# A mixture-of-experts encoder on one core: the first expert's rows are found by counted ranks, and its first 12 weight units are multiplied in one fp32 pass beside the choice for all experts

## The diff under test

- Expert 0's rows no longer come from the list of all experts. Its column of the softmax is turned into a row, VectorE counts for each token how many tokens stand ahead of it (larger, or equal and earlier), partly inside the mixer's last tiles and partly behind the last softmax; the rank becomes a one-hot 128x128 tile for each token tile, and 8 small matmuls give the list of tokens and weights. The gather for expert 0 is issued at the end of the mixer.
- The choice for all experts stays as it was, in 16 rounds on VectorE, and now runs beside expert 0's units. Its lists are turned just ahead of unit 11, and joined behind the split of unit 13.
- The first 12 units of expert 0 (gate 0, up 0, gate 1) are not split: TensorE multiplies the raw fp32 weights with the turned fp32 rows, one fp32 matmul in place of three fp32r ones.
- The first 3 units are loaded at the mixer's end, into space that the mixer has done with; units 3 to 8 wait for the gather, where before all 9 were issued when the mixer was done.
- The last tile's rows h are scaled on ScalarE and multiplied by the gain on GpSimd, and stored behind the 3 loads. The softmax is made in three parts instead of two. Expert 0 is a body of its own ahead of the loop.

```diff
+C_TOKEN = 904
+N_CONST = 912
+NATIVE, OPENING, XG_FIRST = 12, 3, 19456
+AREA_FIRST = 8 * KC * SEQ
...
-        SOFT = (slice(0, NT - 2), slice(NT - 2, NT))
+        SOFT = (slice(0, 4), slice(4, 6), slice(6, NT))
+        row = out[:, 0:4, :].rearrange("p a e -> p (a e)")
+        first_list = proj[1][:, 256:258]
...
             for t in range(NT):
                 sp.wait_ge(mid_taken, NT + t + 1)
                 sp.dma_start(x_mid[t * P:(t + 1) * P, :], x_t[:, t, :]).then_inc(x_stored, 16)
+                if t == NT - 1:
+                    sp.wait_ge(x_stored, 16 * NT)
+                    sp.wait_ge(h_normed, 2 * OPENING)
+                    sp.wait_ge(mid_squared, NT + 2 * OPENING)
+                    sp.wait_ge(routed, 2 * OPENING)
+                    for k in range(OPENING):
+                        load_raw(sp, 0, k, opening[k])
                 sp.wait_ge(h_normed, t + 1)
                 sp.dma_start(h_mid[t * P:(t + 1) * P, :], h2[:, t % 4]).then_inc(h_stored[t % 4], 16)
...
+            pool.wait_ge(row_in, 32)
+            pool.wait_ge(h_normed, NT - 1)
+            pool.wait_ge(row_scaled, 1)
+            nc.gpsimd.tensor_tensor(h2[:, (NT - 1) % 4], h2[:, (NT - 1) % 4], gain_row[:], ALU.mult).then_inc(h_normed, 1)
+            for s in h_stored:
+                pool.wait_ge(s, 16 * (NT // 4))
+            pool.wait_ge(first_listed, 1)
+            pool.indirect_dma_start(xg[:], None, h_mid, bass.IndirectOffsetOnAxis(ap=first_token[:, 0:1], axis=0)
+                                    ).then_inc(gathered, 16)
...
+                if t == 4:
+                    exp_of(0)
+                    nc.scalar.activation(small[:, 2, 0:1], cst[:, C_ONE:C_ONE + 1], ACT.Sqrt)
                 if t == NT - 2:
-                    exp_of(0)
+                    exp_of(1)
...
-            exp_of(1)
+            exp_of(2)
+            act.wait_ge(h_stored[(NT - 1) % 4], 16)
+            nc.scalar.activation(h2[:, (NT - 1) % 4], x_t[:, NT - 1, :], ACT.Copy, scale=stat[:, 4, NT - 1:NT]
+                                 ).then_inc(row_scaled, 1)
...
+            steps = itertools.count(1)
+
+            def count(t, first, end, op, slot, mask=None):
+
+                n = next(steps)
+                if n > 2:
+                    dve.wait_ge(counted, n - 2)
+                to = seen[n % 2][:, 0:end - first]
+                if mask is None:
+                    ins = nc.vector.tensor_scalar(to, row[:, first:end], logit[:, t, 0:1], 0.0, op, ALU.add,
+                                                  accum_out=counts[:, t, slot:slot + 1])
+                else:
+                    ins = nc.vector.scalar_tensor_tensor(out=to, in0=row[:, first:end], scalar=logit[:, t, 0:1], in1=mask,
+                                                         op0=op, op1=ALU.mult, accum_out=counts[:, t, slot:slot + 1])
+                ins.then_inc(counted, 1)
+
+            def count_own(t):
+
+                count(t, t * P, (t + 1) * P, ALU.is_equal, 2, cst[:, C_AFTER:C_AFTER + P])
+
+            def count_early(t):
+
+                count(t, t * P, HALF, ALU.is_gt, 0)
+                if t:
+                    count(t, 0, t * P, ALU.is_ge, 1)
+                count_own(t)
+
             for t in range(NT):
                 take_mid(2, t)
+                if t == 4:
+                    chain.link(nc.vector.memset(counts, 0.0))
+                    nc.vector.tensor_copy(pairs[:, :, 0], cst[:, C_TOKEN:C_TOKEN + NT])
+                    dve.wait_ge(routed, 4)
+                    scale_logits(0, 4)
+                    shift_logits(0)
+                    share_of_sum(0)
+                    dve.wait_ge(softmaxed, 1)
+                    dve.wait_ge(rows_turned, 1)
+                    for t2 in range(2):
+                        count_early(t2)
                 if t == NT - 2:
                     dve.wait_ge(routed, NT - 2)
-                    scale_logits(0, NT - 2)
-                    shift_logits(0)
+                    scale_logits(4, 2)
+                    shift_logits(1)
                 for g, (first, end) in enumerate(MID_GROUPS):
                     if end == t + 1:
                         root_of(g)
+                        if t == NT - 2:
+                            share_of_sum(1)
                         for t2 in range(first, end):
                             if t2 < NT - 1:
                                 norm_mid(t2)
+                if t == 5:
+                    for t2 in range(2, 4):
+                        count_early(t2)
                 if t == NT - 2:
-                    share_of_sum(0)
+                    dve.wait_ge(softmaxed, 2)
+                    for t2 in range(4, 6):
+                        count(t2, 0, HALF, ALU.is_ge, 1)
             for t in (NT - 2, NT - 1):
                 dve.wait_ge(routed, t + 1)
                 scale_logits(t, 1)
-            shift_logits(1)
-            share_of_sum(1)
-            norm_mid(NT - 1)
+            shift_logits(2)
+            share_of_sum(2)
+            dve.wait_ge(softmaxed, 3)
+            nc.vector.tensor_copy(pairs[:, :, 1], logit[:, :, 0])
+            dve.wait_ge(rows_turned, 2)
+            for t in range(4):
+                count(t, HALF, SEQ, ALU.is_gt, 3)
+            for t in range(4, NT):
+                count(t, t * P if t != 4 else HALF, SEQ, ALU.is_gt, 0)
+                count_own(t)
+            count(5, HALF, 5 * P, ALU.is_ge, 3)
+            for t in (6, 7):
+                count(t, 0, t * P, ALU.is_ge, 1)
+            dve.wait_ge(counted, next(steps) - 1)
+            chain.link(nc.vector.tensor_reduce(rank, counts, AX_X, ALU.add))
+            for t in range(NT):
+                nc.vector.tensor_scalar(places[:, t, :], ramp[:], rank[:, t:t + 1], 1.0, ALU.subtract,
+                                        ALU.is_equal).then_inc(placed, 1)
+            dve.wait_ge(listed, 1)
+            nc.vector.tensor_copy(first_token[:], first_list[:, 0:1]).then_inc(first_listed, 1)
+            nc.vector.tensor_copy(first_weight[:], first_list[:, 1:2])
 
...
             def route(t, c):
                 if (t, c) == (NT - 1, 0):
-                    pe.wait_ge(mid_taken, NT + 5)
+                    pe.wait_ge(mid_taken, NT + 7)
...
+
+            def turn_row(tiles):
+
+                for t in tiles:
+                    last = nc.tensor.transpose(row[:, t * P:(t + 1) * P], logit[:, t, 0:1].to_broadcast([P, P]), ident)
+                last.then_inc(rows_turned, 1)
...
+                        if t == 5:
+                            pe.wait_ge(softmaxed, 1)
+                            turn_row(range(4))
...
-            turn_shares(1, (4, 5))
-            pe.wait_ge(softmaxed, 2)
-            turn_shares(1, (6, 7)).then_inc(work_done, 1)
+            pe.wait_ge(softmaxed, 3)
+            turn_row(range(4, NT))
+            turn_shares(1, range(4, NT)).then_inc(work_done, 1)
+            for _ in range(14):
+                nc.tensor.matmul(proj[0][:, 128:256], ident, ident, start=True, stop=True)
+            for t in range(NT):
+                pe.wait_ge(placed, t + 1)
+                last = nc.tensor.matmul(first_list, places[:, t, :], pairs[:, t, :], start=t == 0, stop=t == NT - 1)
+            last.then_inc(listed, 1)
...
+    def native(e, k):
+        return isinstance(e, int) and e == 0 and k < NATIVE
+
+    def splits_to(e, k):
+        return UNITS * e + k + 1 - NATIVE
...
+        left = [early_sb[r][0:ROWS, 0:SEQ // 2] for r in range(2)]
+        xT_full = early_sb[2][:].rearrange("p (c n) -> p c n", c=KC)
...
+        X_LOW_AFTER, ACT_AFTER, LISTS_AT = 4, 14, 11
...
-            with eng.Fori(0, EXPERTS - 1) as e:
+            body(0, False)
+            with eng.Fori(1, EXPERTS - 1) as e:
                 body(e, False)
             body(EXPERTS - 1, True)
...
-            for k in range(RAW):
-                load(0, k)
+            sp.wait_ge(gathered, 16)
+            for k in range(OPENING, RAW):
+                load_raw(sp, 0, k, raw[k])
...
-                    load(e + (k + RAW) // UNITS, (k + RAW) % UNITS)
+                    if native(e, k):
+                        sp.wait_ge(unit_done, PARTS + k + 1)
+                    else:
+                        sp.wait_ge(w_split, splits_to(e, k))
+                    load_raw(sp, e + (k + RAW) // UNITS, (k + RAW) % UNITS, raw[k % RAW])
...
-                act.wait_ge(unit_done, n + 1)
+                if not native(e, k - PARTS):
+                    act.wait_ge(unit_done, n + 1)
...
-            for k in range(AHEAD):
-                split_high(0, k)
-            act.wait_ge(chosen, 1)
-            nc.scalar.activation(pair[0:SECOND, 0, :], top[0:SECOND, :], ACT.Copy)
-            nc.scalar.activation(pair[SECOND:ROWS, 0, :], top[SECOND:ROWS, ::-1], ACT.Copy).then_inc(chosen, 1)
+            for u in range(2):
+                act.wait_ge(x_turned, u + 1)
+                nc.scalar.activation(xT_full[:, 4 * u:4 * u + 4, :], turn[u][:], ACT.Copy).then_inc(x_full, 1)
```

(176 more changed lines are left out.)

92 lines of the change are left out of this document (43 added, 49 removed).

## The program it belongs to

```python
def _expert_choice_moe(h, w_router, w_gate, w_up, w_down):
    b, s, d = h.shape
    capacity = EC_CAPACITY_FACTOR * s // N_EXPERTS
    affinity = jax.nn.softmax((h @ w_router).astype(jnp.float32), axis=-1)
    gate, idx = lax.top_k(jnp.swapaxes(affinity, 1, 2), capacity)
    xg = jax.vmap(lambda hb, ib: hb[ib])(h, idx)
    act = jax.nn.silu(jnp.einsum('becd,edf->becf', xg, w_gate)) * jnp.einsum('becd,edf->becf', xg, w_up)
    y = jnp.einsum('becf,efd->becd', act, w_down) * gate[..., None].astype(h.dtype)
    return jax.vmap(lambda ib, yb: jnp.zeros((s, d), yb.dtype).at[ib.reshape(-1)].add(yb.reshape(-1, d)))(idx, y)
```

## Baseline

| what | value |
| --- | --- |
| median of 3 runs | 2770.03 us (2769.93 to 2770.79) |
| profiled execution, its own time | 2769.89 us |
| its span | 2767.5 us |
| PE busy | 2706.8 us (98%) |
| DVE busy | 1911.7 us (69%) |
| ACT busy | 1621.2 us (59%) |
| POOL busy | 222.1 us (8%) |
| HBM traffic | 249 GB/s over the span |

### Its profile

How to read it: one execution, slowest core, us unless ns; L and a number is a source line. 1 busy time by engine, 2 the same in 40 slices (tenths; PEclk the granted TensorE clock), 3 DMA queues, 4 the chain that set the end, 5 groups by cost and what they waited for, 6 DMA issues and landing times.

```text
span 2767.5 us, 37177 instructions
## 1 busy us (share of the span) xinstructions
PE 2706.8 (98%) x13686; PEld 2334.2 (84%) x13686; DVE 1911.7 (69%) x1945; ACT 1621.2 (59%) x1499; POOL 222.1 (8%) x246
## 2 busy tenths in 40 slices
PE   9999999999999999949999999999999999999997
PEld 8888888888888888848888888888888888888886
DVE  6524426355464224368889888988888888989888
ACT  7233234343452322326877777777777777877776
POOL 0011010100111111000000000000000000000010
PEclk9999999999999999979999999999999999999999
DMA  4123252422534433358999999999999999999997
GB/s 125 49 100 74 64 102 54 82 76 62 99 61 126 97 98 124 114 220 320 389 377 378 384 383 382 375 386 380 382 375 392 373 382 380 390 372 383 379 391 294
DMA packets 253908, 689.98 MB, mean 249 GB/s; under 512 B 18460, under 2 KB 75932, under 8 KB 253824
## 3 DMA queue, kind: packets, MB, share of 16 engines
q1 hardware_dynamic: 227408, 619.91, 60.0%
q0 software_dynamic: 26416, 68.90, 11.1%
HBM read 634.22 MB, written 54.53 MB: 249 GB/s over the span
## 4 chain that ended last, share of the span: by engine, by line
PE 53%; DVE 3%; ACT 0%; issue 0%; DMA 0%; POOL 0%; POOLq 0%; DVEq 0%; ACTq 0%
PE e_gate_ps L2309 17%; PE e_up_ps L2309 17%; PE e_y_ps L2283 17%; PE e_turn L2238 1%; DVE e_part L2071 1%; PE e_turn L2220 0%; DVE e_top_at L2087 0%; DVE e_top L2083 0%; DVE e_silu L2089 0%; DVE e_act L2089 0%; DMA e_xg<-h_mid,e_token_next 0%; DVE e_raw L2125 0%; DVE e_early L2125 0%; ACT e_part L1983 0%; DVE e_xg L2174 0%
## 5 line engine op out<-in xcount | busy, mean ns | idle before, releaser
L2071 DVE TENSOR_TENSOR e_part<-e_raw,e_part 128x2048 fp32r<-128x2048 f32 (+2 forms) x576 | 1196.7, 2111 | 174.5 <-ACT e_part L1983 171.2
L1983 ACT ACTIVATE e_part<-e_raw 128x2048 fp32r<-128x2048 f32 (+2 forms) x576 | 1008.7, 1773 | 305.3 <-PE e_y_ps L2283 166.3
L105 PE MATMUL m_proj<-m_hT,m_w_part 128*128 128x512 f32 (+1 forms) x2280 | 536.9, 393 | 1.8 <-ACT m_stage L624 1.8
L105 PEld LDWEIGHTS m_proj<-m_hT,m_w_part 128*128 128x128 f32 (+1 forms) x2280 | 425.5, 187 | 91.5 <-issue 2.2
L2309 PE MATMUL e_gate_ps<-e_part,e_xgT 128*128 128x512 f32 (+1 forms) x2304 | 494.0, 372 | 0.3 <-ACT e_xgT L1988 0.3
L2283 PE MATMUL e_y_ps<-e_part,e_actT 128*128 128x512 f32 x2088 | 492.5, 392 | 1.0 <-DVE e_actT L2141 1.0
L2309 PE MATMUL e_up_ps<-e_part,e_xgT 128*128 128x512 f32 (+1 forms) x2304 | 489.4, 371 | 0.5 <-DVE e_part L2071 0.5
L2309 PEld LDWEIGHTS e_up_ps<-e_part,e_xgT 128*128 128x128 f32 x2304 | 421.7, 188 | 60.7 <-DVE e_part L2071 0.8
L2309 PEld LDWEIGHTS e_gate_ps<-e_part,e_xgT 128*128 128x128 f32 x2304 | 421.1, 188 | 60.7 <-issue 0.6
L2283 PEld LDWEIGHTS e_y_ps<-e_part,e_actT 128*128 128x128 f32 x2088 | 388.2, 188 | 79.7 <-issue 1.4
L884 DVE TENSOR_TENSOR m_w_part<-m_w_raw,m_w_part 128x1024 fp32r<-128x1024 f32 (+1 forms) x93 | 112.8, 1218 | 137.6 <-ACT m_w_part L547 137.6
(11 more groups left out here) (302 smaller groups left out, 1899.9 us busy)
## 6 DMA issues: line engine op xcount, KB each, us to landing
e_raw<-in_w_down_dram SPq DMA_DIRECT2D x160, 1024.0 KB, 7.8
e_raw<-in_w_gate_dram SPq DMA_DIRECT2D x128, 1024.0 KB, 7.6
e_raw<-in_w_up_dram SPq DMA_DIRECT2D x128, 1024.0 KB, 8.8
e_raw<-in_w_gate_dram SPq DMA_DIRECT2D x64, 768.0 KB, 8.9
e_raw<-in_w_up_dram SPq DMA_DIRECT2D x64, 768.0 KB, 6.0
m_w_raw<-in_w_in_dram SPq DMA_DIRECT2D x64, 512.0 KB, 4.8
ret_sum<-m_stage POOLq DMA_DIRECT2D x64, 256.0 KB, 4.8
gla_sum<-m_stage POOLq DMA_DIRECT2D x64, 256.0 KB, 4.7
```

The source lines that it names most:

```text
L105: last = nc.tensor.matmul(out, x_at(x[xi], kc), w_at(w[wi], kc), start=start and kc == 0 and (xi, wi) == (0, 0), stop=stop and kc == chunk ...
L1983: nc.scalar.activation(part[k % PARTS][0][:, 0:size(k)], raw[k % RAW][:, 0:size(k)], ACT.Copy).then_inc(w_high, 1)
L2071: nc.vector.tensor_tensor(part[k % PARTS][1][:, 0:size(k)], raw[k % RAW][:, 0:size(k)], part[k % PARTS][0][:, 0:size(k)], ALU.subtract).th ...
```

## On the chip

About level: a run takes 0.32% less time than it did.

The changed kernel takes 2761.76 us (median of 7 runs, 2760.42 to 2762.3), the kernel before 2770.38 us (7 runs). The ratio is 0.9968, with a 95% interval of 0.9959 to 0.9978: 8.6 us faster. The profiled execution of the changed kernel took 2760.42 us, the least of the seven; its span is 2758.6 us, 8.9 us less than before.

What follows compares the result with a forecast made beforehand. TensorE was taken to set the pace after a serial chain behind the mixer; 24.5 us of earlier start, less 9.8 for fp32 units, less 1.7, gave a net gain of 13 us: 2757 us, range 2750 to 2765.

Steps and rivals of the forecast that it cites:

- That TensorE sets the pace behind the boundary: Behind the mixer: TensorE waits only 0.5 us in 1440, so what it gains ahead of expert 0 should reach the end.
- That counting and listing end in time for a gather at about 1224 us: Behind the last softmax: counts about 8.5 us, earlier counts' delay 1, turned row 0.8, rank and places 2, list 1.
- That the first unit begins at about 1231 us: Start of expert 0: gather to first turned block 4.7 us, first unit another 1.4, warming maybe one; 24.5 us earlier.
- That the warming matmuls would cost at most 1 us: Ahead of the first unit: the warming matmuls, 5.4 us long, stand behind the gather's issue and may add one us.
- That a plain fp32 product with 512 columns takes 0.90 us and 12 units lose 9.8 us: First 12 units of expert 0: 48 plain fp32 products take 43.3 us, against 33.5 before, so 9.8 us are lost.
- That the choice hides beside the units, with 1.7 us for the late join and the body of its own: Beside expert 0's units: choice ends near 1264, before unit 11 near 1271; late join, splits behind it and peeled body 1.7 us.
- the earlier start: Start of expert 0: the first unit at about 1231 us, which is 24.5 us earlier than before.
- That the clock might stay low through the fp32 units and make the kernel slower: First 12 units: clock stays low, they take 87 us instead of 43, time about 2800 us; chance of slower 0.04.

## Afterwards

### Why the forecast held, and where its sum was off

**The main cause of the outcome.** Before, TensorE waited for 16 serial rounds of choice on VectorE and a gather, from the last softmax product at 1210.68 us to the first unit at 1255.57. The change gives expert 0 its rows by a shorter chain and lets the rounds run beside its first 12 units of weights; the first unit begins at 1238.49, 17.1 us earlier. The 12 units are dearer, 42.8 us instead of 33.8, which gives back 8.95, and small steps in later units bring 0.8: 8.9 us in the profiled executions, 8.6 by the medians (2770.38 to 2761.76 us). The 8.6 are what was left because the boundary between the mixer's and the experts' blocks of code, where all engines wait for GpSimd, kept 7.0 us back: with GpSimd's late gather and its waits taken out of the mixer's block the kernel took 2754.74 us. That the overlap is what pays was shown by taking it away alone: with TensorE held until the choice was done, and the rest of the change in place, the kernel took 2791.41 us in its one run, 29.7 more; in its trace TensorE waited 28.6 us for the choice.

**That TensorE sets the pace behind the boundary, so that a gain there reaches the end: right.** In the changed kernel it waits for 1.5 us in all behind the first unit, as it did before, and 8.1 us won by unit 11 are 8.9 at the end.

**That counting and listing end in time for a gather at about 1224 us: right.** The 15 counts behind the softmax took 8.0 us (1212.07 to 1220.1) against 8.5 forecast; the earlier counts delayed the softmax by 0.1 us, not 1; and the gather was issued at 1223.70 and landed at 1227.95. That execution was the fastest of the seven: in the profiled executions of all four runs that altered a part of the change, the list was copied at 1224.11 to 1224.61 us, not at 1222.67.

**That the first unit begins at about 1231 us, with at most one more for the warming matmuls: wrong, and this is where the missing gain went.** It began at 1238.49. The forecast let the 16 warming matmuls, which only keep TensorE's clock up, run beside the gather and overrun it by 1 us, and put nothing on the boundary between the mixer's and the experts' blocks of code, which stands ahead of them. From the gather's landing to the turn (the transpose) of its rows it was 9.2 us. Two waits lie in it. First, all engines meet at the end of the mixer's block, and GpSimd comes there last: it waits for the list, issues the gather, and then drains, for 6.75 us. The first warming matmul begins at 1230.65, 2.7 us after the rows have landed. Second, the warming matmuls start only there and take 6.5 us at a granted clock of 0.54 in the mean. Moving the gather's issue behind the block's end removed 3.2 us (2758.55 us); taking GpSimd's wait for the list out of the block as well, so that its drain ran ahead of the list, removed 7.0 (2754.74 us), with the first unit at 1232.30. In that run the turn began 1.0 us behind the gather's landing (1229.88 to 1230.92), which is the 1 us forecast, and from the gather's issue to the first unit it took 6.7 us, where the forecast had 7.1. The step that failed is thus the boundary between the two blocks: nothing forecast, 7.0 us measured by the run that takes it off the path. In the kernel before, GpSimd's drain was not on the path: it ended at 1116.4 us, 96 us ahead of the other engines.

**That the warming matmuls would cost at most 1 us: wrong where they stand behind the boundary.** With them left out the kernel took 2758.21 us, 3.6 less. The rest of their 6.5 us was paid back: without them the turn of the rows and the first four units took 3.0 us longer in the trace, where the granted clock was 0.50, that is 1.2 GHz, for the first 4 us of the units, with TensorE idle for 8 us ahead of the turn, and 1.00, 2.4 GHz, behind. The Trainium skill, "TensorE: Matmul & The Clock Gate", section "What's actually happening", says that the throttled clock is the default and activity releases it; the trace agrees with its 0.50 behind the idle stretch and 1.00 behind the busy one.

**That a plain fp32 product with 512 columns takes 0.90 us and 12 units lose 9.8 us: right, a little too dear.** A unit of 4 products takes 3.43 us, 0.858 for each, and the stretch of 12 units lost 8.95 us, 0.25 of them for the turn of the choice's lists. The forecast had taken it from products with 256 columns, two records of 0.24 us each; doubling these gives 0.96, and why it put 0.90 it did not say. The Trainium skill, "FP8 and Floating Point Precision", section "TensorE Precision Notes", says that true fp32 is four passes through the array; an estimate by it, 4 x 512 columns at 2.4 GHz, is 0.853 us, and the trace agrees with its 0.858.

**That the choice hides beside the units, with 1.7 us for the late join and the body of its own: right on the hiding, too much for the rest.** TensorE shows no wait for the lists or for a split in the first 12 units, the choice ended at 1269.4 us, 8.0 ahead of the turn of its lists at 1277.37, and what follows unit 11 gained 0.8 us instead of losing any.

**The sum.** 13 us were forecast: 24.5 for the earlier start, less 9.8, less 1.7. Measured were 17.1, less 8.95, plus 0.8. The start was 7.4 us short, which alone would have left a gain of 5.6 us; the other two terms, 3.3 us better than forecast, hid part of it. That the time came as near to the forecast as it did is in this part luck. With the boundary off the path the gain is 15.5 us (2770.21 to 2754.74 us), more than the forecast.

**That the clock might stay low through the fp32 units and make the kernel slower: did not happen.** In every profiled execution the granted clock was 1.00 from 5 us behind the beginning of the first unit on, at the latest, through the fp32 units and up to 2730 us.

What stays open: what GpSimd's drain does in its 4 us, and why a turn of the later loop is 0.04 us shorter. Nor was it tried whether fewer one-pass units would do, since the choice ended 8.0 us early and a unit is 0.7 us dearer in one pass (3.43 us instead of 2.72), or whether the split units of before could have stood beside the choice; for their low parts VectorE had little room, busy for 19.41 of the 20 us from 1240 to 1260.

### What to carry to other kernels

A serial chain in front of a busy loop is best hidden by finding out what the loop's first pass needs and computing only that ahead, even if the first pass then runs in a dearer form: 8.95 us of dearer matmuls bought the overlap of 34 us of choice. Count the boundary between two blocks of code as an operation with a price, 7.0 us here: the engine that had something to issue there late made all engines wait for its drain, so put that issue, and its waits, behind the boundary. Where matmuls serve only to keep the clock up, let them run beside a transfer that has to be waited for anyway; behind it they cost about half of their length here, 3.6 of 6.5 us.

### What the runs showed of the hardware that was not expected

GpSimd's drain at the end of a block took 4.22 us with nothing ahead of it but an elementwise product that had ended 11 us before, and 6.75 us with an indirect gather issued just ahead; with the gather it ended 2.3 us after the gather's data had landed. In the run that let it begin early it ended 4.25 us after that product (1213.51 to 1217.76). Its length is not fixed: in the kernel before, where GpSimd came to it behind 8 loads of its own, it took 16.1 us, and it ended 2.7 us behind the last packet of GpSimd's queue (1113.65 to 1116.39), as in the changed kernel 2.6 us behind the gather's last packet (1227.61 to 1230.21).

The clock made the list itself cost two prices: the 8 small list matmuls took 1.95 us in the profiled execution of the changed kernel, whose clock was still 1.00 there, 3.1 us behind the last of the matmuls that run beside the counts, and 3.57 us at 0.50 in those of the two runs that moved the gather. In the two that left it where it was, without the warming matmuls and with TensorE held until the choice, they took 3.27 us at 0.56 and 3.58 at 0.50, so moving the gather is not what made the list slower. The 1.6 us between 1.95 and 3.57 are about the spread of the changed kernel's times, 2760.42 to 2762.3 us; that they are its cause was not tried.
